# A column-half order for attention's PV products, output tiles in two parts, and a smaller K/V projection in an eight-core decoder kernel

**Trace summary.** The page is one execution under the profiler, slowest core; times in us unless marked ns, Lnnn a source line. Parts: engine busy times, 40 slices in busy tenths (PEclk is TensorE's granted clock), DMA queues, the critical chain, the costliest instruction groups (busy, mean ns, idle before and its releaser), DMA issues.

```text
span 4736.3 us, 96461 instructions; the slowest of 8 cores (4704.7 to 4736.3 us)
## 1 busy us (share of the span) xinstructions
PE 4432.1 (94%) x34203; PEld 3304.2 (70%) x34206; DVE 3430.1 (72%) x5985; ACT 1241.6 (26%) x2471; POOL 445.8 (9%) x656
## 2 busy tenths in 40 slices
PE   4799999995799999999999999999989899999996
PEld 2577777773477777775535788888854368888885
DVE  5888888888888888884332688888843248888888
ACT  3422211122422221124342212221243332111222
POOL 0000000003000000003000000000030000000003
PEclk6899999997899999999988999999998799999998
DMA  4355555442244444443312344444441135444444
GB/s 112 51 75 72 73 77 76 72 78 40 37 74 80 72 74 79 72 77 63 66 32 45 72 82 82 87 84 81 82 71 32 27 58 87 82 81 84 87 81 119
DMA packets 91854, 340.42 MB, mean 72 GB/s; under 512 B 10688, under 2 KB 12160, under 8 KB 90880
## 3 DMA queue, kind: packets, MB, share of 16 engines
q0 software_dynamic: 86400, 311.89, 39.5%
q1 hardware_dynamic: 4992, 22.34, 1.4%
HBM read 635.84 MB, written 11.19 MB: 137 GB/s over the span
## 4 chain that ended last, share of the span: by engine, by line
PE 87%; DVE 7%; issue 2%; ACT 1%; DMA 1%; DVEq 0%; POOL 0%; ACTq 0%; SPq 0%; POOLq 0%
PE ps L536 36%; PE ps L521 34%; PE ps L899 5%; PE ps L922 5%; PE ps L983 3%; DVE t_arena L390 1%; PE ps L986 1%; DVE t_arena L395 1%; PE ps L817 1%; PE ps L799 1%; DVE t_arena L380 1%; DMA t_h<-x 1%; DMA t_ring<-wd 1%; PE ps L951 1%; DVE t_h L369 1%
## 5 line engine op out<-in xcount | busy, mean ns | idle before, releaser
L536 PE MATMUL ps<-t_arena,t_ring 128*128 128x264 bf16 (+2 forms) x14336 | 1748.9, 283 | 34.0 <-DVE t_h L710 21.9
L521 PE MATMUL ps<-t_arena,t_ring 128*128 128x264 bf16 (+2 forms) x14336 | 1729.4, 283 | 6.2 <-DVE t_arena L302 3.6
L536 PEld LDWEIGHTS ps<-t_arena,t_ring 128*128 128x128 bf16 x14336 | 1385.3, 98 | 387.7 <-issue 72.9
L521 PEld LDWEIGHTS ps<-t_arena,t_ring 128*128 128x128 bf16 x14336 | 1401.3, 98 | 325.0 <-issue 9.3
L710 DVE TENSOR_TENSOR t_h<-ps,t_h 128x528 f32<-128x528 f32 (+2 forms) x1792 | 1289.1, 739 | 170.9 <-PE ps L536 156.7
L573 ACT ACTIVATE t_arena<-ps 128x264 f32<-128x264 f32 (+2 forms) x768 | 311.1, 405 | 1661.6 <-PE ps L521 1652.2
L578 ACT ACTIVATE t_arena<-ps 128x264 bf16<-128x264 f32 (+2 forms) x768 | 309.7, 405 | 857.9 <-DVE ps L656 855.2
L656 DVE SCALAR_TENSOR_TENSOR ps<-ps,t_rstd 128x264 f32<-128x264 f32 (+2 forms) x768 | 349.6, 459 | 247.9 <-PE ps L521 192.6
L1221 POOL DMA_DIRECT2D t_ring<-wu x256 | 135.7, 530 | 1875.9 <-DVE ps L656 754.6
L1221 POOL DMA_DIRECT2D t_ring<-wd x256 | 135.6, 531 | 1599.6 <-PE ps L536 759.9
L899 PE MATMUL ps<-t_arena,t_ring 128*128 128x352 bf16 x1536 | 260.7, 332 | 1.5 <-ACT t_rstd L240 1.5
(11 more groups left out here) (105 smaller groups left out, 2473.4 us busy)
## 6 DMA issues: line engine op xcount, KB each, us to landing
t_ring<-wu POOLq DMA_DIRECT2D x256, 512.0 KB, 7.2
t_ring<-wd POOLq DMA_DIRECT2D x256, 512.0 KB, 7.2
t_ring<-wq POOLq DMA_DIRECT2D x32, 512.0 KB, 5.4
t_ring<-wo POOLq DMA_DIRECT2D x32, 512.0 KB, 5.2
t_h<-x SPq DMA_DIRECT2D x4, 2432.0 KB, 23.1
y<-t_arena SPq DMA_DIRECT2D x16, 528.0 KB, 3.8
t_ring<-wp POOLq DMA_DIRECT2D x8, 512.0 KB, 9.0
t_ring<-wkd POOLq DMA_DIRECT2D x4, 512.0 KB, 8.5
```

The source lines that it names most:

```text
L521: mm = t_.matmul(psb[b][:, 0:n], lhsT=wt[:, kk * 128:(kk + 1) * 128], rhs=hn7[l][:, kk, LEFT[i], s, :], start=(i in (1, 5, 2) and kk == 0) ...
L536: mm = t_.matmul(psb[b + s][:, 0:n], lhsT=wt[:, o + u * 128:o + (u + 1) * 128], rhs=a7[l][:, u, LEFT[i], s, :], start=(i in (1, 5, 2) and ...
```

**Starting point.**

| what | us |
|---|---|
| measured time, two runs | 4723.21 and 5226.28 (median 4974.75) |
| profiled execution | 4737.94 (span of its slowest core 4736.3) |
| spans of the eight cores | 4704.7 to 4736.3, granted clock 0.953 to 0.961 |
| busy: PE, DVE, ACT, POOL | 4432.1 (94%), 3430.1 (72%), 1241.6 (26%), 445.8 (9%) |
| chain that ended last | PE 87%, DVE 7%, ACT 1%, DMA 1% |
| pooling stages, DVE busy | 132.45 of 40 to 186 us; 132.68 of 1125 to 1274 us |
| K/V stage | 2183 to 2253 us, PE busy 69.74, clock 0.97 |
| layer 2: units with queries | 2253 to 2440 us, PE busy 180.19, clock 0.95 |
| layer 2: last units | 2440 to 2515 us, PE busy 57.77, clock 0.64 |
| layer 2: output tiles | 2515 to 2635 us, PE busy 120.00, clock 0.99 |
| layer 3: units with queries | 3495 to 3690 us, PE busy 188.28, clock 0.86 |
| layer 3: last units | 3690 to 3755 us, PE busy 47.73, clock 0.55 |

**Task.**

```python
# layers 0, 1: four channel groups with windows 2, 4, 8, 16
s = c[:, P+1:, sl] - c[:, P+1-w:P+1-w+T, sl]      # running sum of the last w rows
d = s / min(pos + 1, w) - u[:, :, sl]             # pool(u) - u
out_g = d @ w_pool[g]
# after layer 1: 4 key/value heads of 64
k_sh = (rmsnorm(h) @ w_k);  v_sh = (rmsnorm(h) @ w_v)
# layers 2, 3: 32 query heads, 8 for each key/value head, window 128, blocks of 128
s = q @ k.T / 8                                   # own block and the block before
p = exp(s - m) / (sum(exp(s - m)) + exp(sink - m))
h = h + (p @ v) @ w_o
```

**Modification.** The order of the matmuls in a unit's values' product changes: the two 64-column halves of the array (output partitions 0 to 63 and 64 to 127) take turns with each matmul, instead of one half after the other. The work of it stays the same. The first twelve output tiles of an attention layer are computed in two parts: the first 12 of their 16 matmuls stand between the scores and the values' product of units 27 to 35 (nine tiles) and behind them (three tiles), with an addition of their own on VectorE; the last 4 come in the output tiles' own place. Keys are computed once (two weight pieces instead of four), and four DMA transfers copy them to the other partition half. Eight of the ten blocks of values are computed without their keys' columns. Half of ScalarE's scaled copies of the residual move from the blocks to the front of the K/V stage. In the pooling layers the group with window 2 is formed from a halved input by one subtraction, without the running sum. The places of weights in the ring change for layers 2 and 3.

```diff
-        PAIRS = ((0, 2, 4), (0, 2, 4), (0, 2, 4), (4, 0, 2))
+        PAIRS = ((0, 2, 4), (0, 2, 4), (4, 0, 2), (2, 4, 0))
...
+        KV = [("wk", f) for f in range(2)] + [("wv", f) for f in range(4)]
         AT = [[("wq", j, f) for f in range(16)] + [("wo", j, d) for d in range(16)] for j in range(2)]
...
-            put(key, i % 6)
+            put(key, (i + 4) % 6)
...
+            v.tensor_scalar(out=half, in0=gv[:, l, 0:4], scalar1=0.5, scalar2=None, op0=ALU.mult).then_inc(V.mark("half"))
...
-                ga = gv[:, l, c:c + 1]
+                ga = half[:, c:c + 1] if g == 0 else gv[:, l, c:c + 1]
...
-                if wnd == 2:
-                    v.tensor_tensor(out=s[:, 16:n], in0=x[:, 16:n], in1=x[:, 15:n - 1], op=ALU.add).then_inc(V.mark(("S", c)))
-                else:
-                    v.tensor_tensor_scan(out=s[:, 16:n], data0=x[:, 16:n], data1=x[:, 16 - wnd:n - wnd], initial=0.0,
-                                         op0=ALU.add, op1=ALU.subtract).then_inc(V.mark(("S", c)))
+                if g == 0:
+                    v.tensor_tensor(out=t15[:, 0:15], in0=x[:, f0:f0 + 15], in1=x[:, f0 - 1:f0 + 14],
+                                    op=ALU.add).then_inc(V.mark(("S", c)))
+                    v.tensor_tensor(out=dc[:, 0:PE_ - co], in0=x[:, 31:15 + PE_ - cx], in1=x[:, 32:16 + PE_ - cx],
+                                    op=ALU.subtract).then_inc(V.mark(("dp", c)))
+                    v.wait_ge(*V.by(("S", c)))
+                    v.scalar_tensor_tensor(out=t15[:, 0:15], in0=t15[:, 0:15], scalar=2.0, in1=invc[:, g, 0:15],
+                                           op0=ALU.mult, op1=ALU.mult).then_inc(V.mark(("t15", c)))
+                    v.tensor_tensor(out=dc[:, PE_ - co:W - co].rearrange("p (s t) -> p s t", t=8), in0=sview(x, l, 14, 22),
+                                    in1=sview(x, l, 15, 23), op=ALU.subtract)
+                    v.wait_ge(*V.by(("t15", c)))
+                    v.scalar_tensor_tensor(out=dc[:, HALO - co:HALO - co + 15], in0=x[:, f0:f0 + 15], scalar=-2.0,
+                                           in1=t15[:, 0:15], op0=ALU.mult, op1=ALU.add).then_inc(V.mark(("d", c)))
+                    continue
...
             n = 0
-            for f in range(4):
+            for f in range(2):
...
                 for k in range(NCH):
-                    mm = t_.matmul(psb[2 + i % 3][0:r, :], lhsT=hk[:, k, c0 - 32:c0 - 32 + r],
-                                   rhs=wslot(("wv", k // 4))[:, (k % 4) * 512:(k % 4 + 1) * 512], start=(k == 0),
+                    mm = t_.matmul(psb[2 + i % 3][0:r, a:512], lhsT=hk[:, k, c0 - 32:c0 - 32 + r],
+                                   rhs=wslot(("wv", k // 4))[:, (k % 4) * 512 + a:(k % 4 + 1) * 512], start=(k == 0),
                                    stop=(k == NCH - 1))
                     ev = ([("free", ("wv", k // 4))] if i == 9 and k % 4 == 3 else []) + ([("v", i)] if k == NCH - 1 else [])
...
+            for c in range(8, NCH):
+                left(c)
...
             for i, (c0, r) in enumerate(KVB):
                 if i < 8:
-                    left(2 * i)
-                    left(2 * i + 1)
+                    left(i)
...
-            for f in range(4):
+            for f in range(2):
                 for t, (c0, w) in enumerate(TO[1]):
                     v.wait_ge(*P.by(("k", n)))
-                    v.tensor_tensor(out=kT[:, f, c0 - 32:c0 - 32 + w], in0=psb[KB[n % 4]][:, 0:w], in1=rstd[:, c0:c0 + w],
-                                    op=ALU.mult).then_inc(V.mark(("k", n)))
+                    v.tensor_tensor(out=kT[0:64, 2 * f, c0 - 32:c0 - 32 + w], in0=psb[KB[n % 4]][0:64, 0:w],
+                                    in1=rstd[0:64, c0:c0 + w], op=ALU.mult)
+                    v.tensor_tensor(out=kT[64:128, 2 * f + 1, c0 - 32:c0 - 32 + w], in0=psb[KB[n % 4]][64:128, 0:w],
...
+            s.wait_ge(*V.by(("k", 5)))
+            for f in range(2):
+                s.dma_start(out=kT[64:128, 2 * f, :], in_=kT[0:64, 2 * f, :]).then_inc(ld_kd.mark(("low", f)), 16)
+                s.dma_start(out=kT[0:64, 2 * f + 1, :], in_=kT[64:128, 2 * f + 1, :]).then_inc(ld_kd.mark(("high", f)), 16)
...
+        NPT = 12
+        def pe_part(t_, j, n):
             ph = f"a{j}"
             V, P = dve[ph], pe[ph]
             d, (c0, w) = n // 3, TB[n % 3]
             key = ("wo", j, d)
-            if n >= 2:
-                t_.wait_ge(*V.by(("p", n - 2)))
+            t_.wait_ge(*V.by(("pp", n - 2) if n >= 2 else ("q", 46 + n)))
+            t_.wait_ge(*V.by(("o", 26)))
+            t_.wait_ge(*loaded(key))
+            for f in range(12):
+                mm = t_.matmul(psb[6 + n % 2][:, 0:w], lhsT=wslot(key)[:, f * 128:(f + 1) * 128],
+                               rhs=qb_[f // 4][:, f % 4, c0 - HALO:c0 - HALO + w], start=(f == 0), stop=(f == 11))
+            mm.then_inc(P.mark(("pp", n)))
+        def dve_part(v, j, n):
+            ph = f"a{j}"
+            V, P = dve[ph], pe[ph]
+            d, (c0, w) = n // 3, TB[n % 3]
+            v.wait_ge(*P.by(("pp", n)))
+            v.tensor_tensor(out=h[:, d, c0:c0 + w], in0=psb[6 + n % 2][:, 0:w], in1=h[:, d, c0:c0 + w],
+                            op=ALU.add).then_inc(V.mark(("pp", n)))
+        def pe_project(t_, j, n):
+            ph = f"a{j}"
+            V, P = dve[ph], pe[ph]
+            d, (c0, w) = n // 3, TB[n % 3]
+            key = ("wo", j, d)
+            t_.wait_ge(*V.by(("p", n - 2) if n >= 2 else ("pp", NPT - 2 + n)))
             t_.wait_ge(*V.by(("o", NST - 1)))
             t_.wait_ge(*loaded(key))
-            for f in range(NCH):
+            f0 = 12 if n < NPT else 0
+            for f in range(f0, NCH):
                 mm = t_.matmul(psb[6 + n % 2][:, 0:w], lhsT=wslot(key)[:, f * 128:(f + 1) * 128],
-                               rhs=qb_[f // 4][:, f % 4, c0 - HALO:c0 - HALO + w], start=(f == 0), stop=(f == NCH - 1))
+                               rhs=qb_[f // 4][:, f % 4, c0 - HALO:c0 - HALO + w], start=(f == f0), stop=(f == NCH - 1))
             mm.then_inc(P.mark(*([("p", n)] + ([("free", key)] if n % 3 == 2 else []))))
         def dve_project(v, j, n):
...
                 t_.wait_ge(*ld_kb[j].by("kbT"))
+                t_.wait_ge(*ld_kd.by(("high", 1)))
...
             for which in range(2):
                 out = psb[4 + which]
-                for p in range(2):
-                    lo = p * 64
-                    if qb < 8:
-                        for kb in range(2):
-                            wt = v_sb[qb + kb][:, g * 64:(g + 1) * 64] if which == 0 else ones64
-                            mm = t_.matmul(out[lo:lo + 64, :], lhsT=wt, rhs=e[:, kb * 2 + p, :], start=(kb == 0),
+                if qb < 8:
+                    for kb in range(2):
+                        wt = v_sb[qb + kb][:, g * 64:(g + 1) * 64] if which == 0 else ones64
+                        for lo in (0, 64):
+                            mm = t_.matmul(out[lo:lo + 64, :], lhsT=wt, rhs=e[:, kb * 2 + lo // 64, :], start=(kb == 0),
                                            stop=(kb == 1 and which == 0))
-                        if which == 1:
+                    if which == 1:
+                        for lo in (0, 64):
                             mm = t_.matmul(out[lo:lo + 64, :].rearrange("a (j n) -> a j n", j=4), lhsT=ones64[0:64, :],
-                                           rhs=skr[0:64, j, p, 4 * g:4 * g + 4].unsqueeze(2).broadcast_to([64, 4, 128]),
+                                           rhs=skr[0:64, j, lo // 64, 4 * g:4 * g + 4].unsqueeze(2).broadcast_to([64, 4, 128]),
                                            start=False, stop=True)
...
             mm.then_inc(P.mark(("av", i)))
...
                 for n in queries_at(i):
                     pe_query(t_, j, n)
+                if i >= 27:
+                    pe_part(t_, j, i - 27)
                 pe_av(t_, j, i)
+            for n in range(NST - 27, NPT):
+                pe_part(t_, j, n)
             for d in range(NCH):
                 for t in range(3):
                     pe_project(t_, j, 3 * d + t)
...
                 for n in queries_at(i):
                     dve_query(v, j, n)
+                if i >= 27:
+                    dve_part(v, j, i - 27)
             dve_out(v, j, NST - 1)
+            for n in range(NST - 27, NPT):
...
+                        free = pe["kv"].by(("free", KV[i]))
                     else:
-                        free = read_by_mlp(2, i)
+                        free = read_by_mlp(2, stands[key])
                     piece(key, weights_of(key), free)
```

More of the change, by code:

```diff
@@ L88, in build_nc @@
     wpd = din("wp", (2, 4, 128, 2048))
-    wkd = din("wkd", (4, 128, 2048))
+    wkd = din("wkd", (2, 128, 2048))
     wvd = din("wvd", (4, 128, 2048))
@@ L122, in build_nc @@
         ld_esk = sem("ld_esk", 16)
+        ld_kd = sem("ld_kd", 16)
         slot = [sem(f"slot{i}", 16) for i in range(8)]
@@ L157, in build_nc @@
```

(80 more changed lines are left out.)

**Forecast.** TensorE was taken to bound the time where the change acts. Savings of 44 + 44 + 36 + 30 + 10 = 164 us from 4723.21 us gave 4560, shaded to 4570 us, with a range of 4520 to 4630 us.

**Outcome.** Faster: a run takes 3.6% less time than it did.

The changed kernel took 4559.06 us at its lowest, against 4722.49 us for the kernel before, which is 163 us less. The ratio is 0.9643, with a 95% interval of 0.9625 to 0.9661; it goes by the means, which lie 169 us apart. Every kernel here has executions in which one die or both run at a lower clock; they are left out of the comparisons, and where one profiled execution had this on cores 0 to 3 (the second experiment), cores 4 to 7 are read.

A forecast was written before the change was run, and what follows sets the result against it.

The forecast's parts named there:

- layer 3's low clock: Layer 3's clock was 0.86 already, so the sum's 4560 us was shaded a little, to 4570 us.
- The values' product: Each unit's ten matmuls, mostly one after another: column halves overlap like the scores' halves, 2.19 to about 1.3 us.
- The units with queries: 24 full units with queries of each layer, 0.9 us saved by the shorter values' product: 44 us in both.
- The last units: Last nine units of each layer: 4.0 us instead of 6.41, about 22 us less per layer, 44 in both.
- The output tiles: Output stage loses twelve partial tiles but pays 525 ns per addition: about 18 us less per layer, 36 in both.
- The K/V stage: Half of the keys' 34.3 us goes, 17; eight of ten value blocks halve, 13; copies hidden: 30 us.
- The pooling layers: Window-2 chunks lose one 1.48 us pass each, eight times, at the front of a VectorE chain: 10 us.
- a new wait: In the window-2 pooling chunks, a deduction that takes the saving from 11 to 10 us.
- The way to slower: Denser work lowers the clock in all units with queries, some 280 us more, about 4840 us; slower by over 2%: 0.02.

The follow-up runs named there:

- the second experiment: The whole old order of the values' product, sinks included, put back in the changed kernel: 4629.81 us, against 4720.33 us for the kernel before.

**Why the prediction was right, and where a step of it was not.**

The time of 4559.06 us lies in the forecast range of 4520 to 4630 us, 11 us under the forecast of 4570 us, and the forecast's sum, before 10 us were added for layer 3's low clock, was 4560 us.

The main cause of the gain is the order of a unit's values' product: before, a sink matmul (it adds the exponential of the sink to a half's sums) of 64 rows by 64 columns stood between the two column halves, whose other matmuls are 128 by 64, and now both sink matmuls stand together at the end. With the old order put back in the changed kernel the time was 4629.81 us, and cores 4 to 7 took some 65 us more; with the new order alone in the kernel before, the time fell from 4720.33 to 4653.89 us, by 66 us. The parts of output tiles come next, which are the first 12 of the 16 matmuls of twelve tiles, done between and behind the last units: with them left out of the changed kernel cores 4 to 7 took 42 us more. The K/V stage is 30.5 us shorter and the two pooling stages 13.7 us by the traces; no run has these two changes alone. Together that is 152 of the 163 us, and the rest is not assigned.

- **The values' product.** The forecast was that it falls from 2.19 to 1.3 us because its ten matmuls ran mostly one after another, and the two column halves, taking turns, would overlap, as the halves of the scores do. The number held (1.32 us), and the reason was wrong: that it came true is luck as far as taking turns goes, for the same edit also moved the sinks. With the halves issued one after the other, but the two sink matmuls together at the end, the product still took 1.33 us and the kernel 4566.0 us. What held the old order back was the sink matmul of 64 rows by 64 columns between two halves of 128 by 64: the next matmul started 0.33 us after it, and the sums of the second half only then, so that the sums with their sinks took 1.73 us instead of 0.86 us. With that matmul widened to 128 rows the old order took 1.21 us, and the kernel 4564.22 us. The hint was in the trace of before, where four of the ten matmuls, those on the values, took 0.46 us with one half after the other, and so overlapped already. The Trainium skill's page TensorEngine Tiling (Array Packing), section Key Properties, says that a change of tiling mode drains the engine and that different tiles can run matmuls in parallel. The traces agree: a sink matmul on its own took 0.33 us, where 512 columns take 0.22 us in the K/V stage (34.5 us for 160 matmuls) and, per matmul, 0.12 us with overlapping halves (0.46 us for four).
- **The units with queries.** The forecast was 44 us, from 24 full units in each layer at 0.9 us. Layer 2 gave 24.7 us, about the 22 expected, and layer 3 40.3 us on the slowest core. Of the latter some 16 us is that core's clock: before, its 27 units took 220.8 us at 0.85 while core 1's took 205.1 us at 0.92, and after, the two layers stand at 178.8 and 180.5 us, the latter at 0.98. On core 1 the two layers gave 21.6 and 25.6 us, 47 us together. The same units of layer 3 with the old order in the changed kernel took 199.2 us on core 4, so the low clock of that one core was not a fixed cost of the order.
- **The last units.** The forecast was 4.0 us a unit instead of 6.41, and 22 us less per layer. A unit took 3.80 us, but the stretch gave only 16.1 and 14.6 us: the term left out that three of the twelve parts stand behind the last unit, where they add 5.4 us (36 matmuls from 2423.66 to 2429.04 us). The forecast took the gain from two things together, the shorter product and the matmuls that fill the wait. The filling worked as forecast inside a unit: the clock of the stretch went from 0.54 to 1.00 in layer 2, and without the parts a unit took 4.90 us at a clock of 0.58, with a wait of 1.45 us for VectorE. But it hardly shortened the stretch: with the parts left out of the changed kernel the stretch took 42.6 us on the slowest core, and with the new order alone in the kernel before 42.6 us too, against 56.8 us before and 40.6 us with the whole change. The shorter product earned nearly all of this term, and the parts earn theirs in the output tiles.
- **The output tiles.** Of the first twelve output tiles only four of 16 matmuls are left there. Forecast 18 us per layer, measured 21.1 and 19.6 us. The four-matmul tiles wait for VectorE's addition, as forecast: two tiles, eight matmuls, go every 1.75 us, with a wait of 0.39 us.
- **The K/V stage.** Forecast 30 us, measured 30.5 us: half of the keys' 34.3 us, and 13.4 us of the values' 34.5 us. The copies between partitions are off the path, issued up to 2190.95 us with a median of 5.9 us to landing, some 40 us before the first scores (2239.40 us).
- **The pooling layers.** Forecast 10 us, measured 7.0 and 6.7 us. The chunk repeats after 3.46 us instead of 4.95 us, so the pass of 1.48 us came off whole, eight times 1.49 us (12 us); the deduction for a new wait was not needed. The remaining 2 us are not assigned.
- **The way to slower.** The forecast named the lower clock in all the units with queries. It did not come: the granted clock of layer 3's units rose from 0.85 to 0.98. The 10 us that were added to the sum for layer 3's low clock went the wrong way for the same reason.

Some terms came out higher than forecast and one lower. For the units with queries it was 47 us on core 1 and 65 us on the slowest core, where 44 us were forecast; for the last units 31 for 44, and for the output tiles 41 for 36. They partly cancel, and by that luck the sum came so close.

**What to carry to other kernels.**

When small tiles of the array are used together, look for a matmul of another tile shape between them and move it, or pad it to the same shape with zeros: that was worth 65 us here, and padding in the old order came within 5 us of the new order (4564.22 against 4559.06 us). A chain of waits between engines at the end of a phase can cost twice, by the wait and by the clock that falls with it (a unit of 4.90 us at 0.58, 3.80 us at 1.00). Independent matmuls of the next phase are a filling for it. Count their gain in the next phase, where they no longer stand: here 42 us came off the output tiles, while the chain itself was hardly shorter, because each part that stands behind its last link is paid there. Read the start-to-start times of each group in a pattern before naming its cause: the four matmuls on the values overlapped already before, so the cause had to be in the sums and their sinks.

**What the runs showed of the hardware that was not expected.**

- Halves of 128x64 overlap without taking turns. Four matmuls of 512 columns took 0.46 us in either order, and the ten of a unit's product, five for each half, 1.21 us in all when every shape was the same.
- A smaller matmul can cost more than a larger one: the sink of 64 rows cost the product 0.98 us in the old order (2.19 against 1.21 us, two sinks in each), though it reads half the rows.
- A change of shape from 128x64 to 64x64 cost about 0.1 us. From the first matmul of the sums to the first sink it took 0.53 us when the sinks were 64x64, and 0.43 us when they had the sums' shape.
- The clock of the last units differed from core to core in one and the same program: without the parts the slowest core ran nearly all of them in 4.90 us, core 5 two of them in 3.80 us.
- A shorter product need not make a shorter kernel. With the padded sinks it took 1.21 us instead of 1.32 us, but the granted clock in the units with queries was 0.95 to 0.96 instead of 0.97 to 0.99, and the kernel took 4564.22 us instead of 4559.06 us.
